# A third buffer for the latents' convolution tiles in one core's diffusion step

## The chip, the cores and the metric

The kernel runs on one core of a Trainium2 chip. The metric is the device time of one execution in microseconds. Before the change the median of three runs was 2063.11 us (2063.0 to 2068.2).

## The reference

One layer of a hybrid network is applied to 128 context tokens and to 512 latent tokens of width 1024. After a modulated norm, a token mixer computes a state-space half and a convolution half; then an expert retrieval follows. What matters here is the convolution half of the latents and the retrieval:

```python
z = h @ p["w_in"]
u, cb, cc, ch = jnp.split(z, [D_SSM, D_SSM + D_CONV, D_SSM + 2 * D_CONV], axis=-1)
y_conv = cb * short_conv(cc * ch, p["conv_w"], p["conv_b"], rows)
# ... norm per head, joined with the state-space half, y @ w_out, residual
# retrieval: per token and head 16 experts of 16384
hid = jnp.einsum("thkd,td->thk", expert_u[idx], xb).astype(jnp.float32)
act = (jax.nn.gelu(hid) * gate).astype(xb.dtype)
return jnp.einsum("thk,thkd->td", act, expert_v[idx])
```

The three matrices of the convolution (`cc`, `ch`, `cb`) are 1024 x 512 each; cut into 128 output channels they give twelve tiles of 128 x 8 x 128 floats, 512 KB each.

## The kernel before, in words

All engines run programs of their own and meet at semaphores. The 640 tokens are five blocks of 128: block 0 is the context, blocks 1 to 4 the latents. The retrieval loops over 40 groups G (a block and one of eight heads). A group has 16 rows per token: GpSimd issues one indirect gather per row (L1714; 128 tokens, 8 KB each), VectorE forms its dot product (L1540), ScalarE the gelu (L1115), VectorE the row weights (L1549, L1552), and TensorE adds the weighted rows (`add_rows`, L789). There are eight row slots: a gather waits until the matmuls of the row eight before it have ended (`v_done`). Rows go in pairs g, eight pairs to a group; VectorE computes the first dot product of a pair before it makes the weights of the pair before.

The mixer of the latents is interleaved with the eight groups of block 0. Its steps n = 8 G + g are called `latent_front(n)` on TensorE, ScalarE and VectorE, behind the row work of the pair. Steps 0 to 3 are the four matmul groups of the gate (L844) on the two halves of `wt`. Steps 4 to 27 are the convolution: tile = (n - 4) / 2, its first half (four matmuls of the eight blocks of D) in the even step and its second half in the odd one (L859, eight instruction records to a half, since each float matmul is recorded in two). Tiles come in the order cc, ch, cb for each of four slices; the steps behind them copy, multiply and convolve (ScalarE L1174, VectorE L1601 to L1610, which waits for the third tile of the slice). `zl_mm` counts the gate groups and then the tiles.

The order on TensorE in a pair is: at g = 2 the spread of the next expert numbers, at g = 5 the query projection of a later head (`query`, L738) and its scores, then `add_rows`, then `latent_front`. On ScalarE the copy of the query stands ahead of the gelu of pair 5.

All plain loads are issued by SyncE, in one program order, and each waits for what it needs before the next can be issued. `load_query(u)` (L428) brings 1 MB of query weights for one head, 1 KB of contiguous data at a time, into the one buffer `wqb`, once the query before it has been computed (`q_mm`). `load_conv_lat(n)` (L432) brings tile n into half n % 2 of `wt`, once the tile two before it (or, for the first two, the gate groups on that half) has been computed. The loop at L440 orders these: tile 0 at step 1, tile 1 at step 3, and from step 5 tile (n - 1) / 2 at each odd n to 23; at steps 5, 13, 21, 29 a query load follows. So query 3 is issued behind tile 2 and ahead of tile 3, query 4 behind tile 6 and ahead of tile 7, query 5 behind tile 10 and ahead of tile 11.

`mixc`, the first 1024 columns of `mix_r`, holds the mixer's output for the context. Its last readers are the matmuls of `out_ctx` (L700). SyncE waits for those (`zoc_mm`, L417) before it loads the latents' residual, ahead of the loop.

Of the kernel before, what the change touches and what calls it, by code (L numbers as in the profile page):

```python
# [14 lines left out]
KD = D // P  # L15
CTX = 128
LAT = 512
T = CTX + LAT
# [61 lines left out]
def build(nc, xT, condT, cols, w_mod, w_u, w_tiles, w_o, ssm, bc, dskip, skT, w_query, table, y_out, st_out, kfull):  # L80
    ctx = ExitStack()
    with ctx:
# [3 lines left out]
        def sem(name):  # L86
            return ctx.enter_context(nc.semaphore(name))

        bank = [ctx.enter_context(nc.psum_tensor(f"bank{i}", [P, 512], F32)) for i in range(8)]
# [3 lines left out]
        mix_r = sb("mix_r", [P, KD * T])  # L93
# [3 lines left out]
        def part(r, a, n):  # L97
            return r[:, a:a + n]

        hT = hT_r[:, :].rearrange("p (k t) -> p k t", k=KD)  # L100
# [47 lines left out]
        ccl = part(r2, 11264, 512)  # L148
        cvl = part(r2, 11776, 512)
        wt = part(r2, 13312, 2048).rearrange("p (a k m) -> p a k m", a=2, k=KD)  # L150
        wtc = [part(x_r, 1024 * (i + 1), 1024).rearrange("p (k m) -> p k m", k=KD) for i in range(4)] + [wt[:, i, :, :] for i in range(2)]
        rsl = part(r2, 15360, LAT)
        sql = [part(r2, 15872, LAT), part(r2, 16384, LAT)]
# [139 lines left out]
        zl_mm = sem("zl_mm")  # L293
# [46 lines left out]
        wol_in = [sem(f"wol_in{i}") for i in range(4)]  # L340
        wm_in = [sem(f"wm_in{i}") for i in range(8)]
        wtc_in = [sem(f"wtc_in{i}") for i in range(6)]
        wtl_in = [sem(f"wtl_in{i}") for i in range(2)]
        row_in = [sem(f"row_in{i}") for i in range(SLOTS)]

        NPR = TOPK // 2
# [14 lines left out]
        @block.sync  # L361
        def _(sp):
            w_mod_v = w_mod.rearrange("(k p) m -> p k m", p=P)

            def load_mod(n):

                if n >= 8:
                    sp.wait_ge(mod_mm, n - 7 if n < 10 else n - 1)
                slot = n if n < 8 else n % 2
                sp.dma_start(wms[slot], w_mod_v[:, n % KD, n // KD * 2048:(n // KD + 1) * 2048]).then_inc(wm_in[slot], 16)  # L370

            def load_conv_ctx(q):
                if q >= 6:
                    sp.wait_ge(zc_mm, q - 5)
                sp.dma_start(wtc[q % 6], w_tiles[3 * (q % 4) + q // 4]).then_inc(wtc_in[q % 6], 16)

            sp.dma_start(condr[:, :, :], condT).then_inc(ld_cond, 16)
            sp.dma_start(colv[:, :], cols).then_inc(ld_cond, 16)
            sp.dma_start(ssmv[:, :, :], ssm).then_inc(ld_ssm, 16)
            for j in range(4):  # L380
                sp.dma_start(hT[:, 2 * j:2 * j + 2, :], xT[:, 2 * j:2 * j + 2, :]).then_inc(ld_x[j], 16)
            sp.dma_start(bcs, bc).then_inc(ld_bc, 16)
            for n in range(8):
                load_mod(n)
            sp.dma_start(wu, w_u).then_inc(ld_wu, 16)
            sp.dma_start(dsk[0:NCH, :], dskip).then_inc(ld_dsk, 16)
            sp.dma_start(sk[:, :, :], skT).then_inc(ld_sk, 16)
            for n in range(8, 18):
                load_mod(n)
            sp.wait_ge(bpt_mm, 13)  # L390
            sp.dma_start(xtc, xT[:, :, 0:CTX]).then_inc(ld_xc, 16)
            sp.wait_ge(d_mm, 1)
            for q in range(4):
                load_conv_ctx(q)
            sp.wait_ge(us_mm, 2)
            for q in range(4, 6):
                load_conv_ctx(q)
            for n in range(18, 22):
                load_mod(n)
            for q in range(6, 10):  # L400
                load_conv_ctx(q)
            for n in range(22, 24):
                load_mod(n)
            for q in range(10, 12):
                load_conv_ctx(q)
            sp.wait_ge(zc_mm, 10)
            sp.dma_start(woB, w_o[:, 4:8, :, :]).then_inc(ld_wob, 16)
            sp.wait_ge(zc_mm, 12)
            for j in range(2):
                sp.dma_start(wt[:, j, :, :], w_tiles[NCONV + j]).then_inc(wtg_in, 16)  # L410
            sp.wait_ge(mod_mm, 24)
            sp.dma_start(woA, w_o[:, 0:4, :, :]).then_inc(ld_woa, 16)
            sp.wait_ge(scan_ctx, 1)
            sp.dma_start(st_out, fin[:, :, :]).then_inc(st_dma, 16)
            sp.wait_ge(scan_lat, 1)
            sp.dma_start(wqa, w_query[:, :, 0:DQ]).then_inc(ld_wq0, 16)
            sp.wait_ge(zoc_mm, 2)  # L417
            sp.dma_start(xtl, xT[:, :, CTX:T]).then_inc(ld_xl, 16)

            def load_query(u):  # L420
                if u == 1:
                    sp.wait_ge(yl_mm, 4)
                elif u <= HEADS:
                    sp.wait_ge(q_mm, u)
                else:
                    sp.wait_ge(lq_mm, 2 * (u - HEADS))
                h = u % HEADS
                sp.dma_start(wqb, w_query[:, :, h * DQ:(h + 1) * DQ]).then_inc(ld_wq, 16)  # L428

            def load_conv_lat(n):  # L430
                sp.wait_ge(zl_mm, 2 * n + 2 if n < 2 else n + 3)
                sp.dma_start(wt[:, n % 2, :, :], w_tiles[n]).then_inc(wtl_in[n % 2], 16)  # L432

            def load_out_lat(m):
                sp.wait_ge(zol_mm, m - 3)
                sp.dma_start(woA[:, m - 4, :, :], w_o[:, m, :, :]).then_inc(wol_in[m - 4], 16)

            load_query(1)
            load_query(2)
            for n in range(NPR * HEADS):  # L440
                if n in (1, 3):
                    load_conv_lat(n // 2)
                if 5 <= n < 25 and n % 2:
                    load_conv_lat((n - 1) // 2)
                if n in (34, 35, 36, 37):
                    load_out_lat(n - 30)
                if n % NPR == 5:
                    load_query(n // NPR + 3)
            for u in range(11, NQC):
                load_query(u)  # L450
                if u == 12:
                    sp.wait_ge(out_ready, 1)
                    sp.dma_start(y_out[:, :, 0:P], peer.rearrange("p (k t) -> p k t", k=KD)).then_inc(out_dma, 16)
            for b in range(1, NBLK):
                sp.wait_ge(out_ready, b + 1)
                sp.dma_start(y_out[:, :, b * P:(b + 1) * P], peer.rearrange("p (k t) -> p k t", k=KD)).then_inc(out_dma, 16)
            sp.wait_ge(out_dma, 16 * NBLK)
            sp.wait_ge(st_dma, 16)
# [3 lines left out]
        def _(pe):  # L462
            mm = nc.tensor.matmul
# [86 lines left out]
            for m in range(KS):  # L550
                for k in range(KD):
                    last = mm(bank[4][:, m * P:(m + 1) * P], wu[:, k, m * P:(m + 1) * P], hT[:, k, 0:CTX], start=(k == 0), stop=(k == KD - 1))
# [15 lines left out]
            for gq in range(4):  # L568
                last = mm(bank[3][:, gq:gq + 1], dsk[0:NCH, gq * P:(gq + 1) * P], ident[0:NCH, 0:1], start=True, stop=True)
# [3 lines left out]
            for g in range(16):  # L573
                if g >= 2:
                    pe.wait_ge(s_ev, g - 1)
                for j in range(2):
                    q = 2 * g + j
                    for r in range(2):
                        for a in range(2):
                            last = mm(bank[4 + g % 2][64 * a:64 * a + 64, (2 * j + r) * NCH:(2 * j + r + 1) * NCH],  # L580
                                      BPT[:, q, r, 64 * a:64 * a + 64], U[:, 2 * (q % NPAIR) + a, :], start=True, stop=True)
# [7 lines left out]
            for d in range(2):  # L589
                for gq in range(4):  # L590
                    for r in range(2):
                        for j in range(4):
                            q = d * NPAIR + gq * 4 + j
                            last = mm(bank[2 + d][TG * j:TG * j + TG, gq * P:(gq + 1) * P], Bd[:, r, q, :],
                                      CP[:, r, q, d:d + Q, :].rearrange("p j c -> p (j c)"), start=(r == 0), stop=(r == 1))
# [7 lines left out]
            for a in range(2):  # L603
                for s in range(Q):
                    lag0 = (Q - 1 - s) * GC
                    for j in range(4):
                        if a and s == 0 and j >= 2:
# [3 lines left out]
                        last = mm(bank[MBANK[a][j]][col32, :], esel[row, a, s % 2, :], Ksb[row, :, lag0:lag0 + P],  # L611
                                  start=(s % 2 == 0), stop=(s % 2 == 1))
# [23 lines left out]
            for i in range(4):  # L636
                for term in range(5):
                    r = (term - 1) // 2
                    for a in range(2):
                        for j in range(4):  # L640
# [4 lines left out]
                            if term == 0:  # L645
                                last = mm(out, U[:, g, 0:TG], M[:, g, :], start=True, stop=False)
                            elif term % 2:
                                last = mm(out, HH[half, 0:TG, r, 0, pr], CP[half, r, pr, 1:Q + 1, :].rearrange("p j c -> p (j c)"),
                                          start=False, stop=False)
# [185 lines left out]
            def latent_front(n):  # L835
# [13 lines left out]
                if 4 <= n < 28:  # L849
                    tile, half = (n - 4) // 2, (n - 4) % 2  # L850
                    i, r = tile // 3, tile % 3
                    if half == 0:
                        pe.wait_ge(wtl_in[tile % 2], (tile // 2 + 1) * 16)
                        if i == 0 and r < 2:
                            pe.wait_ge(sgl_ev, 3 + r)
                        if i:
                            pe.wait_ge((ccl_ev, chl_ev, cbl_ev)[r], i)
                    for k in range(4 * half, 4 * half + 4):
                        last = mm(bank[(4, 5, 7)[r]][:, :], wt[:, tile % 2, k, :], hT[:, k, CTX:T], start=(k == 0), stop=(k == KD - 1))  # L859
                    if half:  # L860
                        last.then_inc(zl_mm, 1)
                if n in (12, 18, 24, 30):
# [916 lines left out]
```

## Time and profile before

| | |
|---|---|
| median of 3 runs | 2063.11 us (2063.0 to 2068.2) |
| the profiled execution | 2061.84 us, its span 2060.0 us |
| PE, DVE, ACT, POOL busy in the span | 59%, 69%, 18%, 36% |
| gathers (L1714) | 640, 671.13 MB, 79.7% of the time of 16 DMA engines |
| TensorE on the convolution tiles (L859) | 95.1 us busy, 16.5 us idle before it for a load of a tile |

A row's times are microseconds from the start of the span. PE is TensorE (PEld its weight loads), DVE VectorE, ACT ScalarE, POOL GpSimd, SPq the queue of SyncE. "r" is the storage in which `wt`, `wqb` and the row slots lie.

### The profile page before, as it was taken

What the parts mean: (1) busy time and instruction counts of PE and PEld (TensorE: products, weight loads), DVE (VectorE), ACT (ScalarE), POOL (GpSimd) and SP (SyncE); (2) the same over time, 40 slices, a digit from 0 to 9 for tenths busy, and PEclk for the clock granted to TensorE, in tenths of its full rate; (3) what the DMA queues carried; (4) which work ended last, traced back from release to release, by engine and by line L of the source; (5) the groups of instructions that cost most, each with busy time, mean ns of one, the idle gap of its engine ahead of it and who ended that gap; (6) DMA issues with size and microseconds to landing.
All of it is one profiled execution on the core that took longest, in us unless ns stands there. A gap on an engine that the chain in (4) does not pass through costs nothing.

```text
span 2060.0 us, 24679 instructions
## 1 busy us (share of the span) xinstructions
PE 1217.8 (59%) x8810; PEld 503.6 (24%) x8810; DVE 1430.6 (69%) x3796; ACT 375.8 (18%) x832; POOL 742.5 (36%) x680
## 2 busy tenths in 40 slices
PE   4987879797986766677454334354444445444443
PEld 2675753333332322222121000020100012100001
DVE  8536546686776577666777777778767777877674
ACT  2231244111222221111121011011100111110001
POOL 5000013232443333434444444444444444444441
PEclk8998989898996777677565555565555556555555
DMA  8335349898998999999999999999999999999995
GB/s 325 126 113 183 141 174 395 328 386 325 389 401 330 369 389 413 398 405 398 393 420 419 422 419 407 414 420 416 407 415 413 420 409 413 416 415 418 414 415 216
DMA packets 125947, 746.05 MB, mean 362 GB/s; under 512 B 12080, under 2 KB 34864, under 8 KB 40320
## 3 DMA queue, kind: packets, MB, share of 16 engines
q0 software_dynamic: 92160, 671.13, 79.7%
q1 hardware_dynamic: 33664, 73.35, 10.0%
q8 instruction: 69, 1.13, 0.2%
q14 instruction: 54, 0.44, 0.1%
HBM read 741.78 MB, written 2.65 MB: 361 GB/s over the span
## 4 chain that ended last, share of the span: by engine, by line
DMA 32%; PE 31%; DVE 24%; issue 11%; ACT 2%; POOL 0%; DVEq 0%; POOLq 0%; SPq 0%; ACTq 0%
DMA r<-table,gidx 29%; DVE r L1540 7%; PE bank L789 7%; PE bank L757 6%; PE bank L859 3%; DMA r<-w_tiles 2%; PE bank L870 2%; PE bank L511 2%; DVE wgt L1552 1%; PE bank L518 1%; PE bank L738 1%; PE bank L624 1%; PE bank L806 1%; DVE i L1488 1%; DVE i L1482 1%
## 5 line engine op out<-in xcount | busy, mean ns | idle before, releaser
L1714 POOL DMA_INDIRECT r<-table,gidx x640 | 710.9, 1111 | 1163.4 <-PE bank L789 914.6
L1540 DVE CUSTOM_DVE_ANT_0 r<-r 128x1024 f32<-128x1024 f32 x640 | 780.1, 1224 | 311.9 <-DMA r<-table,gidx 295.7
L789 PE MATMUL bank<-r,wgt 128*32 128x512 f32 x2560 | 541.3, 932 | 743.9 <-DVE wgt L1552 743.8
L789 PEld LDWEIGHTS bank<-r,wgt 128*32 128x32 f32 x2560 | 61.1, 130 | 1119.7 <-DVE wgt L1552 1057.6
L1115 ACT ACTIVATE r<-r 128x2 f32<-128x2 f32 x320 | 65.1, 204 | 1072.1 <-DVE r L1540 1071.6
L757 PE MATMUL bank<-hT_r,r 128*128 128x512 f32 x256 | 119.5, 621 | 0.9 <-ACT hT_r L976 0.9
L1549 DVE TENSOR_TENSOR r<-r 128x2 f32<-128x2 f32 x320 | 50.2, 157 | 92.6 <-ACT r L1115 92.6
L859 PE MATMUL bank<-hT_r,r 128*128 128x512 f32 x192 | 95.1, 641 | 16.5 <-DMA r<-w_tiles 16.5
L1552 DVE TENSOR_TENSOR wgt<-fold,r 128x64 f32<-128x64 f32 x320 | 72.0, 225 | 11.1
L1115 ACT ACT_TABLE_LOAD x53 | 68.0, 1283 | 0.9
L757 PEld LDWEIGHTS bank<-hT_r,r 128*128 128x128 f32 x256 | 49.6, 200 | 74.3 <-issue 74.3
L870 PE MATMUL bank<-mix_r,r 128*128 128x512 f32 x128 | 60.8, 618 | 0.0
L775 PEld LDWEIGHTS bank<-r,ident 128*32 128x32 f32 x1280 | 44.3, 142 | 54.9 <-DVE r L1519 50.6
L859 PEld LDWEIGHTS bank<-hT_r,r 128*128 128x128 f32 x192 | 37.4, 203 | 75.5 <-issue 56.4
L1540 DVE DVE_READ_ACCUMULATOR2_ANT r<- 128x1 f32 x640 | 52.7, 82 | 0.0
L806 PE MATMUL bank<-ident,hT_r 128*32 128x128 f32 x1280 | 49.2, 320 | 5.7 <-ACT mix_r L1074 3.9
L1111 ACT ACT_TABLE_LOAD x40 | 51.3, 1283 | 0.7
L806 PEld LDWEIGHTS bank<-ident,hT_r 128*32 128x32 f32 x1280 | 45.4, 132 | 20.9 <-issue 10.1
L775 PE MATMUL bank<-r,ident 128*32 128x8 f32 x1280 | 47.9, 197 | 3.6 <-DVE r L1519 3.6
L1481 DVE MAX8 r<-r 128x8 f32<-128x128 f32 x80 | 19.3, 284 | 31.7 <-ACT r L1107 16.1
L475 PE MATMUL bank<-r,cond 128*32 128x256 f32 x384 | 29.2, 439 | 15.2 <-DMA r<-w_mod 15.2
L1705 POOL MEMSET r<- 128x512 f32 x1 | 0.5, 524 | 100.1 <-PE bank L580 100.1
(316 smaller groups left out, 1425.8 us busy)
## 6 DMA issues: line engine op xcount, KB each, us to landing
r<-w_mod SPq DMA_DIRECT2D x24, 1024.0 KB, 7.2
r<-w_query SPq DMA_DIRECT2D x16, 1024.0 KB, 9.3
r<-table,gidx POOLq DMA_INDIRECT x640, 10.7
r<-w_tiles SPq DMA_DIRECT2D x18, 512.0 KB, 8.3
x_r<-w_tiles SPq DMA_DIRECT2D x8, 512.0 KB, 4.5
hT_r<-xT SPq DMA_DIRECT2D x4, 640.0 KB, 5.9
y_out<-r SPq DMA_DIRECT2D x5, 512.0 KB, 24.5
r<-w_u SPq DMA_DIRECT2D x1, 2048.0 KB, 31.2
```

The source lines that it names most:

```text
L757: last = mm(bank[2 + h][:, :], wqb[:, k, h * P:(h + 1) * P], hT[:, k, CTX:T], start=(k == 0), stop=(k == KD - 1))
L775: last = mm(bank[3][TG * s:TG * s + TG, 8 * tg:8 * tg + 8], ident[:, TG * tg:TG * tg + TG], gi[:, :, 4 * s:4 * s + 4], start=True, stop=True)
L789: last = mm(bank[ACC[b % 2][h]][to:to + TG, :], wgt[:, g % 2, e, :], rows[:, k % SLOTS, D + h * 512:D + (h + 1) * 512], start=(G % HEADS = ...
L806: last = mm(bank[at[k // 4]][TG * s:TG * s + TG, (k % 4) * P:(k % 4 + 1) * P], hT[:, k, t0:t0 + TG], ident[:, :], start=True, stop=True)
L859: last = mm(bank[(4, 5, 7)[r]][:, :], wt[:, tile % 2, k, :], hT[:, k, CTX:T], start=(k == 0), stop=(k == KD - 1))
L870: last = mm(bank[OUT_BANK[m % 3]][:, :], woA[:, m % 4, k, :], mixl[:, k, :], start=(k == 0), stop=(k == KD - 1))
L1111: A(e16, top, ACT.Exp, bias=small[:, 0:1], accum_out=small[:, 1:2]).then_inc(exp_done, 1)
L1115: A(gel[:, par, 2 * g:2 * g + 2], hid[:, par, 2 * g:2 * g + 2], ACT.Gelu_apprx_tanh).then_inc(gelu_done, 1)
L1540: V.tensor_tensor_reduce(rows[:, s, 0:D], rows[:, s, 0:D], h2r[tg], 1.0, 0.0, ALU.mult, ALU.add, hid[:, par, k:k + 1]).then_inc(dot_done, 1)
L1549: wl(tt(a, a, gate[:, par, 2 * g:2 * g + 2], ALU.mult))
L1552: tt(wgt[:, g % 2, :, :], fold[:, :].rearrange("p (a m) -> p a m", a=1).broadcast_to([P, 2, TG]), a.rearrange("p (g m) -> p g m", m=1).bro ...
L1714: G_.indirect_dma_start(rows[:, k % SLOTS, :], None, table, bass.IndirectOffsetOnAxis(gidx[:, e, k:k + 1], 0)).then_inc(row_in[k % SLOTS], 16)
```

## The change

The tiles get a third place, the storage of `mixc`, and three semaphores. Tile n goes to place (n + 2) % 3, so tile 0 goes to the new place, without a wait, and tiles 1 and 2 to the halves of `wt`. Each later tile waits for the tile three before it. In SyncE's loop every load is called one tile earlier: tile 0 before step 1, tile 1 at step 1, tile 2 at step 3, and tile (n + 1) / 2 at each odd n from 5 to 21. TensorE reads tile n from its place and waits on its semaphore.

```diff
+        wtl = [wt[:, 0, :, :], wt[:, 1, :, :], part(mix_r, 0, 1024).rearrange("p (k m) -> p k m", k=KD)]
...
-        wtl_in = [sem(f"wtl_in{i}") for i in range(2)]
+        wtl_in = [sem(f"wtl_in{i}") for i in range(3)]
...
             def load_conv_lat(n):
-                sp.wait_ge(zl_mm, 2 * n + 2 if n < 2 else n + 3)
-                sp.dma_start(wt[:, n % 2, :, :], w_tiles[n]).then_inc(wtl_in[n % 2], 16)
+                if n:
+                    sp.wait_ge(zl_mm, 2 * n if n < 3 else n + 2)
+                slot = (n + 2) % 3
+                sp.dma_start(wtl[slot], w_tiles[n]).then_inc(wtl_in[slot], 16)
...
-                if n in (1, 3):
-                    load_conv_lat(n // 2)
-                if 5 <= n < 25 and n % 2:
-                    load_conv_lat((n - 1) // 2)
+                if n in (0, 1, 3):
+                    load_conv_lat((n + 1) // 2)
+                if 5 <= n < 23 and n % 2:
+                    load_conv_lat((n + 1) // 2)
...
-                        pe.wait_ge(wtl_in[tile % 2], (tile // 2 + 1) * 16)
+                        pe.wait_ge(wtl_in[(tile + 2) % 3], (tile // 3 + 1) * 16)
...
-                        last = mm(bank[(4, 5, 7)[r]][:, :], wt[:, tile % 2, k, :], hT[:, k, CTX:T], start=(k == 0), stop=(k == KD - 1))
+                        last = mm(bank[(4, 5, 7)[r]][:, :], wtl[(tile + 2) % 3][:, k, :], hT[:, k, CTX:T], start=(k == 0), stop=(k == KD - 1))
```

## Rows read from the trace of the kernel before

**Rows 1.** Chain of waits, 240 to 560 us: start, duration, what (x instructions).
```profile
356.73 22.08 DMA r<-w_tiles
378.85 6.31 PE bank L859 x8
...
466.16 25.12 DMA r<-w_tiles
491.32 6.40 PE bank L859 x8
```
**Rows 2.** Timeline of PE: start, duration, line, x instructions, [idle before, releaser].
```profile
372.51 1.93 PE L789 MATMUL bank<-r,wgt 128*32 128x512 f32 x8 [1.64 <-DVE wgt L1552]
...
438.45 3.70 PE L859 MATMUL bank<-hT_r,r 128*128 128x512 f32 x8
...
478.23 1.02 PE L789 MATMUL bank<-r,wgt 128*32 128x512 f32 x5
```
**Rows 3.** DMA issues begun in 345:347, 356:357.5, 455:458, 466:467: count, size, us to landing.
```profile
r<-w_query SPq DMA_DIRECT2D x1, 1024.0 KB, 29.5
...
r<-w_tiles SPq DMA_DIRECT2D x1, 512.0 KB, 22.1
...
r<-w_query SPq DMA_DIRECT2D x1, 1024.0 KB, 31.0
r<-w_tiles SPq DMA_DIRECT2D x1, 512.0 KB, 8.7
...
r<-w_tiles SPq DMA_DIRECT2D x1, 512.0 KB, 25.1
```
**Rows 4.** Timeline of SyncE's issues, 230 to 560 us.
```profile
346.13 0.65 SPq L428 DMA_DIRECT2D r<-w_query  x1
...
456.56 0.55 SPq L428 DMA_DIRECT2D r<-w_query  x1
```
**Rows 5.** Windows: stretch, length, busy per engine, clock, DMA share, GB/s.
```profile
380.00:390.00 10.00, 10.00 (x28) 3.51 (x30) 3.49 (x8) 0.17 (x1) 1.87 (x2) 0.79 0.45 165
490.00:520.00 30.00, 28.21 (x107) 12.95 (x108) 11.43 (x36) 5.04 (x9) 8.41 (x8) 0.89 0.68 243
540.00:600.00 60.00, 59.07 (x253) 24.13 (x246) 41.42 (x107) 9.20 (x22) 25.96 (x22) 1.00 1.01 408
600.00:660.00 60.00, 36.25 (x171) 14.39 (x169) 40.69 (x98) 15.36 (x28) 21.52 (x17) 0.74 0.89 341
1000.00:2060.00 1060.00, 460.10 (x3301) 116.28 (x3299) 780.12 (x2156) 144.14 (x349) 450.84 (x406) 0.53 0.99 406
```
**Rows 6.** Timeline of PE after short and longer waits.
```profile
413.57 1.94 PE L789 MATMUL bank<-r,wgt 128*32 128x512 f32 x8 [4.28 <-DVE wgt L1552]
415.44 5.09 PE L859 MATMUL bank<-hT_r,r 128*128 128x512 f32 x8
...
609.66 1.07 PE L789 MATMUL bank<-r,wgt 128*32 128x512 f32 x8 [2.12 <-DVE wgt L1552]
```
**Rows 7.** Timeline of DVE: row weights of steps 11, 27, 28, and the multiplication behind tile 11.
```profile
378.39 0.23 DVE L1552 TENSOR_TENSOR wgt<-fold,r 128x64 f32<-128x64 f32 x1
...
484.73 0.22 DVE L1552 TENSOR_TENSOR wgt<-fold,r 128x64 f32<-128x64 f32 x1
...
488.91 0.23 DVE L1552 TENSOR_TENSOR wgt<-fold,r 128x64 f32<-128x64 f32 x1
502.38 0.69 DVE L1610 TENSOR_TENSOR mix_r<-r,bank 128x512 f32<-128x512 f32 x1 [13.25 <-PE bank L859]
```
**Rows 8.** Waits of DVE, 500 to 660 us: total, times, longest.
```profile
DVE r L1540 <- DMA r<-table,gidx: 11.9, 8, 3.1
```
**Rows 9.** Query 2's issue in 293:294; a dot product in DVE's timeline.
```profile
r<-w_query SPq DMA_DIRECT2D x1, 1024.0 KB, 27.9
...
326.98 1.23 DVE L1540 CUSTOM_DVE_ANT_0 r<-r 128x1024 f32<-128x1024 f32 x1 [1.26 <-DMA r<-table,gidx]
```
**Rows 10.** Timeline of PE: the matmuls of query 5.
```profile
506.81 3.73 PE L738 MATMUL bank<-hT_r,r 128*128 128x128 f32 x32
```

## The prediction

> **What bounds the kernel now.** I read the page first: its lines and its slices show three engines and the DMA all busy, so no share of the span decides anything. The chain of waits comes next, cut to the stretch in which the changed loads run. It is mostly TensorE work, with two long pieces that are a load of a convolution tile [rows 1]: 22.08 us up to 378.85 and 25.12 us up to 491.32. Behind each stand eight matmuls of 6.31 and 6.40 us. Eight such matmuls at the full clock take 3.6 us [rows 2], so the engine had also lost its clock.
>
> Third, the timeline of TensorE tells how long it stood still [rows 2]. Before the first load it is free at 372.51 + 1.93 = 374.44 and waits 4.41 us; before the second it is free at 478.23 + 1.02 = 479.25 and waits 12.07 us. The loop order in the code says which tiles these are: tile 3 (step 10) and tile 11 (step 26, the last). The other ten tiles cause no wait.
>
> Fourth, the DMA issues say why these two [rows 3]. Tile 3 took 22.1 us and tile 11 took 25.1 us to land; tile 10, issued 10 us before tile 11, took 8.7 us. What the two late ones share is what SyncE issued just ahead of them: a query load [rows 4]. Query 3, issued at 346.13, lands at 346.13 + 29.5 = 375.6, and tile 3 lands 3.2 us after it. Query 5, issued at 456.56, lands at 487.6, and tile 11 3.7 us after it. So both tiles stand in line behind a slow query load. Tile 10 stood just ahead of query 5 and was not late, under the same gathers.
>
> Last, the windows: the DMA engines fall idle behind each stall and hardly elsewhere in this stretch [rows 5]. Their share is 0.45 at 380 to 390 and 0.68 at 490 to 520, but 1.01 at 540 to 600 and 0.99 for the last 1060 us. The rest of the kernel is bound by gathers that are chained to the earlier ones, so a gather that starts sooner here is a gather that ends sooner at the end, as long as the DMA engines are free for it.
>
> **The change, part by part.** It adds a 4 KB per partition view in storage whose last reader is long waited for by SyncE, one semaphore, and no instruction but for one wait taken away: twelve tile loads and 192 matmuls before and after. Whether a weight tile lies in one place or another shows in no row as a difference between tiles; I take zero.
>
> *Order on SyncE's queue.* Each program point that issued tile n now issues tile n+1, with the same condition; tile 0 goes out with no condition behind query 2. At step 5, tile 3 now waits for tile 0's matmuls and goes out ahead of query 3; tile 4 takes the place behind it. At step 21, tile 11 goes out ahead of query 5, and no tile stands behind that. Query 3 waits as long as before: the wait ahead of it is the same one, under another tile's number.
>
> *Stall 1 goes.* Tile 3 is issued just ahead of query 3, near 346, and, by the 8.7 us of a tile ahead of a query, lands near 355; TensorE wants it at 374.44. The engine came out of short waits then and ran its eight row matmuls in 1.93 instead of 1.0 us [rows 2], so this half starts at the low clock: 5.09 us, the time of eight such matmuls after a cold start [rows 6]. It ends at 379.53 instead of 385.16: 5.6 us. Bounds: 4.4 if it takes the 6.31 us again; 6.3 if it runs at 3.6 us, because then the next row weights, ready at 378.39 + 0.23 [rows 7], end the wait. I take 5.6. Next in line is tile 4, behind query 3, so at 378.85 like tile 3 before; it is wanted near 385.1, after two row steps and half of tile 3. Cover: 6.3 us.
>
> *Stall 2 goes.* Tile 11 is issued with tile 8's end and lands 8.7 us later, some 14 us before use. Its first half would run 479.25 to 482.88. What is late next is VectorE's row weights for step 27, ready at 484.73 + 0.22 [rows 7]: a TensorE wait of 2.3 us in place of 12.07. Row matmuls to 486.2, second half to 489.8; the weights of step 28 are ready at 489.14. VectorE's multiplication that now starts at 502.38, after 13.25 us of waiting, can start at 489.9: 12.5 us. If the clock fell in that 2.3 us, the two groups would cost 1.94 + 5.09 instead of 1.0 + 3.6, and 10.1 us remain; after a wait of 2.12 us it had not fallen [rows 6], so I take 12.5.
>
> *The gathers.* Everything on TensorE and VectorE behind 502 moves forward by 12.5 us, but the DMA engines had only 0.32 x 30 = 9.6 us idle between 490 and 520 [rows 5]. So the rows run 2.9 us behind the shifted work. From 540 to 600 the DMA is full and cannot catch up, and VectorE already waits for rows there, 11.9 us in 8 waits from 500 to 660 [rows 8]. At 600 to 660 the share is 0.89, 6.6 us idle, and the debt ends. So 0 to 2.9 us of the gain are lost; nothing in the rows prefers an end, and I take 1.5. At stall 1 the idle 5.5 us of 380 to 390 covers the 5.6.
>
> *The opening.* Tile 0 is issued some 22 us sooner, but behind query 2, which lands 27.9 us after 293 [rows 9]; so it lands about when it did. Tile 1 then follows at once, where the old order issued it near 327. That puts 0.52 MB before the rows for which VectorE waits at 326.98 [rows 9]: at 408 GB/s up to 1.3 us. The gather in question had begun long before; I take 0.4, from bounds of 0 and 1.3.
>
> **Sum.** 5.6 + 12.5 - 1.5 - 0.4 = 16.2 us. The profiled execution took 2061.84 us (span 2060.0 and 1.84 around it), so 2045.6 for its like; the median of the runs is 1.27 above it, so 2046.9. With all bounds good: 6.3 + 12.5 = 18.8, 2044.3. With all bad: 4.4 + 10.1 - 2.9 - 1.3 = 10.3, 2052.8.
>
> **Rivals.**
>
> *The lateness is the gathers' and not the query's.* Then tile 11, issued near 450.4 on the shifted clock, would need its 25.1 us again and land at 475.5, against a wish at 473.6 (479.25 - 5.6): a wait of 1.9 us, and up to 2.8 us for the lost clock. Against it: tile 10 in 8.7 us beside query 5 [rows 3]. For it: both late tiles fell into a full DMA. Gain 16.2 - 1.9 to 4.7, so 2049 to 2051.6. The Trainium skill (DMA: Bandwidth & Descriptors, Queues, rings and completion order) speaks for it: it says that a later transfer on one ring may complete before an earlier one, so that completion is not first in, first out. By that rule alone a tile need not wait for the query, and putting it in front would buy little; the same section also says that descriptors are taken up in ring order, and the 3.2 and 3.7 us between query and tile agree with that half.
>
> *A query becomes the late load.* TensorE wants query 5 at 506.81 [rows 10] less 12.5 and 5.6, so at 488.7. It is issued near 450.9 and takes 31.0 us: 481.9, a margin of 6.8 us. If the denser gathers stretch it by a third it lands at 492, and the wait and the clock cost 3.5 to 6 us: 2050.5 to 2053. For it: query loads are the slowest on this queue. Against it: they were measured in a full DMA already.
>
> *The gathers bind from here to the end and swallow all.* The DMA's share after 1000 is 0.99. If the idle DMA at 490 to 520 were made up for later whatever happens, the time would stay at 2063. Against it: a gather is issued only when row matmuls have freed its slot, so all later ones move with this stretch, and a share of 0.99 leaves 11 us in 1060 for making up anything.
>
> *Slower.* One mechanism: the starved query, grown. With no idle DMA left, query 5 would have to land 16.2 + 6.2 = 22.4 us after 488.7, so 60 us after its issue, twice the 31.0 seen. It costs anything only from 37.8 us on. Then 2069.5 or more.
>
> **How the numbers follow.** Forecast 0.81: 2046.9, with 2044 to 2050 as its own range. Gathers' lateness 0.05; late query 0.05; swallowed 0.07; slower 0.02. The range 2042.5 to 2053 takes in all bounds of the terms, the first two rivals, and 1.5 us on the low side for the spread of runs; swallowed and slower stay out. About 0.3% (6.2 us) can be told from no change: faster 0.90 (the forecast and the first two rivals, less 0.01), same 0.08, slower 0.02.
>
> **What would show it.** In the profile after: no wait for tile loads on the convolution line (16.5 us now); tile 3 and tile 11 landing in about 9 us, tile 4 in some 22; tile 3's first half near 5 us and tile 11's near 3.6; TensorE's next wait behind tile 11 for row weights, about 2 us; the query's margin at step 29; and the DMA's share at 475 to 495 without the hole. I am wrong if tile 11 still takes 25 us, if a wait for a query of over 1 us stands on TensorE, or if the waits are gone and the span has lost less than 10 us.

## The result and the profile after

The changed kernel takes 2051.42 us in the median of 6 runs (2044.25 to 2057.76), the kernel before 2065.38 in 6 runs (2063.0 to 2068.2; three of them are those that the forecast started from): ratio 0.9941, 95% interval 0.9924 to 0.9959, so 12.2 us (8.5 to 15.7); the two medians themselves lie 14.0 us apart, inside that interval. Forecast were 2046.9 us and a gain of 16.2. The profiled execution took 2044.25 us, its span 2042.5. Lines stand three further down than before (L859 is L862, L789 L792, L738 L741, L1552 L1555, L1610 L1613, L432 L435), but L428 is L429.

Chain of waits of the kernel after, 240 to 560 us (start, duration, what), at the two places of [rows 1]:
```profile
372.45 1.93 PE bank L792 x8
374.38 4.86 PE bank L862 x8
...
479.08 1.86 PE bank L792 x8
480.95 4.48 PE bank L862 x8
```
No load of a tile is left in it. In the waits of PE, 240 to 600 us (in all, times, longest), the two waits for tiles are gone, and those for row weights are longer; there were 29.9 us in 13 of these before:
```profile
PE bank L792 <- DVE wgt L1555: 38.9, 17, 10.3
PE bank L809 <- ACT mix_r L1077: 3.9, 1, 3.9
PE bank L747 <- ACT r L1093: 3.8, 8, 0.5
...
```
Timeline of PE, kernel after, at both places (columns as in [rows 2]):
```profile
372.45 1.93 PE L792 MATMUL bank<-r,wgt 128*32 128x512 f32 x8 [1.38 <-DVE wgt L1555]
374.31 4.93 PE L862 MATMUL bank<-hT_r,mix_r 128*128 128x512 f32 x8
...
479.08 1.86 PE L792 MATMUL bank<-r,wgt 128*32 128x512 f32 x8 [2.13 <-DVE wgt L1555]
480.88 4.55 PE L862 MATMUL bank<-hT_r,r 128*128 128x512 f32 x8
...
489.89 3.73 PE L741 MATMUL bank<-hT_r,r 128*128 128x128 f32 x32
```
Tile 3's first half starts 4.5 us sooner and takes 4.93 us; the half in step 27 starts right behind the row matmuls, but these waited 2.13 us for their weights and ran slow, 1.86 and then 4.55 us in place of 1.0 and 3.6. Query 5 is not waited for. Timeline of SyncE's issues, kernel after (start, duration):
```profile
289.40 0.54 SPq L429 DMA_DIRECT2D r<-w_query  x1
289.99 0.83 SPq L435 DMA_DIRECT2D mix_r<-w_tiles  x1
312.28 12.15 SPq L435 DMA_DIRECT2D r<-w_tiles  x2
345.71 0.33 SPq L435 DMA_DIRECT2D mix_r<-w_tiles  x1
346.08 0.55 SPq L429 DMA_DIRECT2D r<-w_query  x1
...
436.25 14.34 SPq L435 DMA_DIRECT2D r<-w_tiles  x2
450.63 43.58 SPq L429 DMA_DIRECT2D r<-w_query  x2
```
The order is the planned one: tile 3 at 345.71 ahead of query 3, tile 11, the second of the two issues from 436.25 on, just ahead of query 5 at 450.63. The DMA issues begun in 450 to 452 give tile 11's landing, 8.4 us where it was 25.1 in [rows 3]:
```profile
r<-w_query SPq DMA_DIRECT2D x1, 1024.0 KB
r<-w_tiles SPq DMA_DIRECT2D x1, 512.0 KB, 8.4
```
Windows of the kernel after (stretch, length, busy per engine, clock, DMA share, GB/s), as in [rows 5]:
```profile
380.00:390.00 10.00, 10.00 (x38) 4.41 (x35) 3.43 (x8) 0.60 (x1) 4.82 (x4) 1.00 0.99 369
480.00:490.00 10.00, 10.00 (x33) 3.67 (x26) 6.14 (x12) 0.20 (x1) 4.78 (x4) 0.87 1.00 393
490.00:520.00 30.00, 25.24 (x109) 10.97 (x108) 24.43 (x66) 8.62 (x16) 9.48 (x9) 0.95 0.98 386
```
The holes of the DMA, 0.45 and 0.68, are 0.99 and 0.98; between 480 and 490, where the slow matmuls lie, the granted clock is 0.87. The multiplication that ended 13.25 us of waiting [rows 7] waits 2.26, in DVE's timeline behind the weights of step 28:
```profile
482.99 0.23 DVE L1555 TENSOR_TENSOR wgt<-fold,r 128x64 f32<-128x64 f32 x1
485.47 0.69 DVE L1613 TENSOR_TENSOR mix_r<-r,bank 128x512 f32<-128x512 f32 x1 [2.26 <-PE bank L862]
```
What the profile shows beside the plan is the opening. Timeline of PE, kernel after, steps 4 and 5:
```profile
326.90 1.06 PE L792 MATMUL bank<-r,wgt 128*32 128x512 f32 x8 [2.83 <-DVE wgt L1555]
...
328.86 3.60 PE L862 MATMUL bank<-hT_r,mix_r 128*128 128x512 f32 x8
...
338.47 1.20 PE L792 MATMUL bank<-r,wgt 128*32 128x512 f32 x8 [1.26 <-DVE wgt L1555]
339.61 2.08 PE L851 MATMUL bank<-r,ones 128*128 128x512 f32 x2
341.47 4.20 PE L862 MATMUL bank<-hT_r,mix_r 128*128 128x512 f32 x8
```
and the same two steps in the kernel before:
```profile
328.60 1.06 PE L789 MATMUL bank<-r,wgt 128*32 128x512 f32 x8 [1.55 <-DVE wgt L1552]
...
330.56 3.60 PE L859 MATMUL bank<-hT_r,r 128*128 128x512 f32 x8
...
340.18 1.06 PE L789 MATMUL bank<-r,wgt 128*32 128x512 f32 x8 [1.26 <-DVE wgt L1552]
...
342.13 3.60 PE L859 MATMUL bank<-hT_r,r 128*128 128x512 f32 x8
```
The wait ahead of step 4 grew from 1.55 to 2.83 us, and step 5 ran partly at the low clock.

**Where the time went.** Every gather is released by the row matmuls of an earlier step, so the starts of the gathers (GpSimd's timeline) time each stretch. Below, per profiled run: the start of gather 0; from there to the gather that step 6 releases; the stretch with stall 1 (release of step 10 to that of 11); the one with stall 2 (26 to 28); from step 28 to gather 100; gather 0 to 100; and gather 100 to the last. All us; the two kernels first, then the experiments below. Some expectations count to the start of step 6's row matmuls instead, 1.9 us ahead of the gather that they release (55.9 for 57.78 in the kernel before).
```
           start    to 6  10-11  26-28  28-g100  to g100  g100-639
before    289.73   57.78  11.72  24.16   107.73   322.12   1413.76
after     286.15   61.31   5.85  13.17   107.82   308.87   1412.98
b_again   294.94   57.45   9.13  23.52   107.74   318.57   1413.05
b_extra   288.95   62.03  10.67  24.08   108.29   325.54   1415.90
b_swap    288.88   57.43   6.22  13.18   108.25   305.81   1412.31
b_q8k     288.83   58.67   5.92  13.48   107.80   306.05   1413.14
a_again   289.09   61.74   5.98  13.18   107.74   308.77   1416.59
a_third   294.42   58.81   5.30  11.52   108.26   305.00   1418.72
a_late0   288.88   61.69   5.97  13.19   107.73   308.73   1413.51
a_late1   293.41   57.51   6.13  13.17   107.73   305.32   1415.39
a_q8k     291.18   58.21   5.81  13.18   107.72   305.63   1416.44
a_both    293.73   57.89   5.99  13.19   107.73   305.53   1413.67
```
Between before and after: stall 1 gives 11.72 - 5.85 = 5.87 us, stall 2 gives 24.16 - 13.17 = 10.99, the opening takes 61.31 - 57.78 = 3.53, and with 0.08 lost in the stretches between, 13.25 remain at gather 100. The rest of this pair's 17.6 us is 3.58 from where gather 0 happened to start and 0.78 from the tail. Both differ between executions of one kernel by more than that: gather 0 starts at 286.15, 289.09 and 294.42 in three runs of the changed kernel, and the tail takes 1412.98 to 1418.72.

### The profile page after: what moved, and what is told of

Same layout as the page of the kernel before. It is cut to its first block, busy times and chain, and to the rows that moved or that the text cites. A ratio compares the mean times of both kernels' runs of the same rounds, so it can differ in the third digit from the quotient of the medians.

```text
span 2042.5 us, 24679 instructions
## 1 busy us (share of the span) xinstructions
PE 1213.0 (59%) x8810; PEld 499.2 (24%) x8810; DVE 1430.0 (70%) x3796; ACT 375.8 (18%) x832; POOL 742.9 (36%) x680
## 4 chain that ended last, share of the span: by engine, by line
PE 31%; DMA 29%; DVE 26%; issue 11%; ACT 2%; POOL 0%; DVEq 0%; POOLq 0%; SPq 0%; ACTq 0%
DMA r<-table,gidx 29%; DVE r L1543 8%; PE bank L792 7%; PE bank L760 5%; PE bank L862 2%; PE bank L873 2%; PE bank L514 2%; DVE wgt L1555 1%; PE bank L741 1%; PE bank L521 1%; PE bank L809 1%; PE bank L627 1%; DVE r L1511 1%; DVE i L1491 1%; DVE i L1485 1%
## 5 line engine op out<-in xcount | busy, mean ns | idle before, releaser
L792 PE MATMUL bank<-r,wgt 128*32 128x512 f32 x2560 | 542.8, 932 | 746.0 <-DVE wgt L1555 721.6
L792 PEld LDWEIGHTS bank<-r,wgt 128*32 128x32 f32 x2560 | 61.5, 131 | 1122.2 <-DVE wgt L1555 1034.5
L760 PE MATMUL bank<-hT_r,r 128*128 128x512 f32 x256 | 118.6, 617 | 0.9 <-ACT hT_r L979 0.9
L1552 DVE TENSOR_TENSOR r<-r 128x2 f32<-128x2 f32 x320 | 50.0, 156 | 85.1 <-ACT r L1118 85.1
L1555 DVE TENSOR_TENSOR wgt<-fold,r 128x64 f32<-128x64 f32 x320 | 72.0, 225 | 11.1
L760 PEld LDWEIGHTS bank<-hT_r,r 128*128 128x128 f32 x256 | 49.3, 198 | 73.3 <-issue 73.3
L862 PE MATMUL bank<-hT_r,r 128*128 128x512 f32 x128 | 60.6, 616 | 0.0
L1114 ACT ACTIVATE r<-r,small 128x16 f32<-128x16 f32 x40 | 12.3, 308 | 119.4 <-DVE pos L1504 119.4
```

The costliest lines, as they stand in the source:

```text
L760: last = mm(bank[2 + h][:, :], wqb[:, k, h * P:(h + 1) * P], hT[:, k, CTX:T], start=(k == 0), stop=(k == KD - 1))
L792: last = mm(bank[ACC[b % 2][h]][to:to + TG, :], wgt[:, g % 2, e, :], rows[:, k % SLOTS, D + h * 512:D + (h + 1) * 512], start=(G % HEADS = ...
L862: last = mm(bank[(4, 5, 7)[r]][:, :], wtl[(tile + 2) % 3][:, k, :], hT[:, k, CTX:T], start=(k == 0), stop=(k == KD - 1))
L1114: A(e16, top, ACT.Exp, bias=small[:, 0:1], accum_out=small[:, 1:2]).then_inc(exp_done, 1)
L1552: wl(tt(a, a, gate[:, par, 2 * g:2 * g + 2], ALU.mult))
L1555: tt(wgt[:, g % 2, :, :], fold[:, :].rearrange("p (a m) -> p a m", a=1).broadcast_to([P, 2, TG]), a.rearrange("p (g m) -> p g m", m=1).bro ...
```

## Experiments

Theories on the stalls: the queries' loads, which move in 1 KB pieces, hold up the tile behind them (mine, Q in the expectations), against lateness that comes from the dense gathers (the rival, G). On the opening: tile 1 sent at step 1 (T), against tile 0 sent behind query 2 (O), against chance.

**a_again**, the changed kernel once more, and **b_q8k**, the kernel before with the query weights laid out so that each partition's 8 KB are contiguous; the order of loads stays.
```diff
-            sp.dma_start(wqa, w_query[:, :, 0:DQ]).then_inc(ld_wq0, 16)
+            sp.dma_start(wqa, w_query[:, 0, :, :]).then_inc(ld_wq0, 16)
...
-                sp.dma_start(wqb, w_query[:, :, h * DQ:(h + 1) * DQ]).then_inc(ld_wq, 16)
+                sp.dma_start(wqb, w_query[:, h, :, :]).then_inc(ld_wq, 16)
...
-    out["w_query"] = a["w_query"][0].reshape(KD, P, -1).transpose(1, 0, 2)
+    out["w_query"] = a["w_query"][0].reshape(KD, P, HEADS, DQ).transpose(1, 2, 0, 3)
```


> The changed kernel once more, for its spread and a second profile. Theory S (the gain in this stretch is fixed, and what differs between executions lies ahead of it or in the clock): the two waits for tiles are gone in this profile too, step by step the row gathers run 5 to 7 us ahead of the kernel before behind tile 3 and a further 10 to 13 us ahead behind tile 11, counted from the start of the first gather, and the executions differ by their start of the gathers or by a few matmul groups at the low clock. Rival R (a stall comes back in some executions): a profile with a total near 2052 to 2056 shows a wait for a tile or a query of 5 us or more again. Time 2046 to 2056; ratio to the kernel before 0.992 to 0.995.

> The kernel before, two buffers and the old order, with one thing changed: the query weights are laid out so that a load of one head reads 8 KB in one piece per partition, where it read eight pieces of 1 KB. Theory Q (a tile is late because it stands behind a query load whose 1 KB pieces get little of the DMA engines beside gathers of 8 KB pieces): queries 3 and 5 land in 6 to 13 us instead of 29.5 and 31.0, tiles 3 and 11 land in under 13 us, the two waits for tiles (16.5 us) go without any third buffer, and the time falls by 14 to 18 us or more, to 2047 to 2051. Rival G (the gathers alone make loads late in a full DMA): tiles 3 and 11 still take over 18 us, the waits stay above 10 us in sum, and the time falls by less than 5 us.

Measured: a_again 2050.40 us (2044.72 to 2058.39, 6 runs), ratio 0.9935 (0.991 to 0.996), with the same losses in the opening and at step 27. b_q8k 2046.32 us (2042.81 to 2053.57), ratio 0.9916 (0.9893 to 0.9939), with no third buffer: tile 11, still issued behind query 5, lands 8.1 us after its issue, and PE waits for no tile. In b_q8k's timeline of SyncE's issues and its DMA issues of 460 to 484 us:
```profile
450.20 0.49 SPq L428 DMA_DIRECT2D r<-w_query  x1
459.80 0.33 SPq L432 DMA_DIRECT2D r<-w_tiles  x1
...
r<-w_tiles SPq DMA_DIRECT2D x1, 512.0 KB, 8.1
```
So the rival falls: the gathers are as dense as in the changed kernel and the tile is in time. The queues of the DMA say why (packets, MB, share). Kernel before, 460 to 484 us, query 5 and tile 11 under way:
```profile
q0 software_dynamic: 1129, 8.22, 83.3%
q1 hardware_dynamic: 1123, 1.51, 17.9%
```
and b_q8k, 346.5 to 356.5 us, query 3 under way:
```profile
q0 software_dynamic: 317, 2.33, 60.1%
q1 hardware_dynamic: 287, 1.57, 38.7%
```
The gathers (q0) and the plain loads (q1) get packet for packet, 1129 to 1123 and 317 to 287. A plain load with 1.3 KB to a packet (1.51 MB / 1123) beside gathers with 7.3 KB thus moves 18% of their bytes (1.51 / 8.22); with 5.5 KB it moves two thirds (1.57 / 2.33). The Trainium skill (DMA: Bandwidth & Descriptors, Queues, rings and completion order) says that an engine takes turns between the queues by whole packets; the counts agree.

**a_q8k**, the changed kernel with that layout (the same three lines).

> The changed kernel with that layout of the query weights too. Theory Q: no tile and no query was waited for any more, so beside the kernel with the layout alone the third buffer brings nothing: equal within 3 us, both 14 to 20 us below the kernel before. If the third buffer has a worth of its own (a tile that is late for another reason), this one is faster than the layout alone by over 5 us.

Measured: 2047.47 us (2040.12 to 2051.72), ratio 0.991 (0.9888 to 0.9933); to gather 100 it takes 305.63 us, b_q8k 306.05. With fast queries the third buffer adds nothing that these runs can tell. The opening costs little here too, though tile 1 goes out at step 1: PE waits 0.36 us ahead of step 4, and step 6 is at 58.21.

**a_late0**, the changed kernel with tile 0 held to step 1, as before.
```diff
-                if n:
-                    sp.wait_ge(zl_mm, 2 * n if n < 3 else n + 2)
+                sp.wait_ge(zl_mm, max(2 * n, 2) if n < 3 else n + 2)
```


> The changed kernel with one part undone: tile 0 is held back until step 1 of the latents' matmuls, where it was issued before the change; all other tiles keep the new order and the third buffer. Theory O (the early tile 0 takes transfer time from the first rows; the rows of the first five steps came 1.8 us later against the first gather): these rows come back, the wait of VectorE for rows before step 5 falls by 1 to 2 us, and the time is 1 to 4 us below the changed kernel, the upper end if the clock of TensorE does not dip at step 5. Rival (the opening was a chance of that one execution): no difference beyond 1 us, and step 5 as late after the first gather as in the changed kernel.

Measured: 2053.17 us (2047.32 to 2055.16), ratio 0.9942 (0.9924 to 0.9961); step 6 at 61.69, and PE still waits 2.62 us ahead of step 4. The early tile 0 is not what the opening costs.

**a_late1**, the changed kernel with tile 1 held until the second half of the gate is done; tile 0 stays early.
```diff
-                    sp.wait_ge(zl_mm, 2 * n if n < 3 else n + 2)
+                    sp.wait_ge(zl_mm, 4 if n < 3 else n + 2)
```


> The changed kernel with one other part undone: tile 1 is held back until step 3 of the latents, where it was issued before the change; tile 0 goes out at once, and the rest is as changed. Theory T (tile 1, now issued at step 1, carries its 0.52 MB between the rows of steps 3 to 5; they come later, TensorE waits over 2.5 us and takes steps 4 and 5 at the low clock): the row matmuls of step 6 begin 56 to 57 us after the first gather instead of 59.5 and 59.9 in the two profiles of the changed kernel, and the time is 2 to 4 us below it, 2046 to 2049. Rival (the opening of the one profile of the kernel before was a lucky one, and nothing in the order of tiles matters): 59 to 60 us again, and no difference beyond 1 us.

Measured: 2046.55 us (2045.51 to 2050.83, 6 runs), ratio 0.9929 (0.991 to 0.9948). The intervals of its ratio and of the changed kernel's overlap, so the time does not tell them apart; the trace does. Step 6 is at 57.51, as in before; in PE's timeline of a_late1, the wait ahead of step 4 is 1.38 us and both steps run at the full clock:
```profile
332.00 1.07 PE L792 MATMUL bank<-r,wgt 128*32 128x512 f32 x8 [1.38 <-DVE wgt L1555]
...
333.96 3.60 PE L862 MATMUL bank<-hT_r,mix_r 128*128 128x512 f32 x8
...
343.58 1.07 PE L792 MATMUL bank<-r,wgt 128*32 128x512 f32 x8 [1.26 <-DVE wgt L1555]
...
345.54 3.60 PE L862 MATMUL bank<-hT_r,mix_r 128*128 128x512 f32 x8
```

**b_extra**, the kernel before with one more, unused load of 512 KB behind tile 0 at step 1, where the change sends tile 1.
```diff
+                if n == 1:
+                    sp.dma_start(part(mix_r, 0, 1024).rearrange("p (k m) -> p k m", k=KD), w_tiles[1]).then_inc(extra_in, 16)
...
+            sp.wait_ge(extra_in, 16)
```


> The kernel before with one load added that nobody uses: 512 KB of a tile into the free storage, issued right behind tile 0 at step 1. It adds only the suspected cost of the opening. Theory T: the row matmuls of step 6 begin 59 to 60 us after the first gather instead of 55.9; the two waits for tiles stay, about as long; the time is 2 to 5 us above the kernel before. Rival: 0.5 MB cost at most their own transfer time, 1.3 us, step 6 begins at 57.2 or less and the time is within 1.5 us.

Measured: step 6 at 62.03, 4.3 to 4.6 us later than in the two runs of the kernel before. In its timeline of PE the clock falls at step 4:
```profile
329.02 1.94 PE L793 MATMUL bank<-r,wgt 128*32 128x512 f32 x8 [2.84 <-DVE wgt L1556]
...
332.75 4.87 PE L863 MATMUL bank<-hT_r,r 128*128 128x512 f32 x8
```
The time is 2062.68 us (2054.26 to 2073.03), ratio 1.001 (0.9989 to 1.0031): 4 us of the opening are not resolved in it. That 512 KB at this place delay the opening is shown by the trace alone.

**b_swap**, the kernel before with queries 3 to 5 sent one tile later; no buffer, no layout changed.
```diff
-                if n % NPR == 5:
+                if n % NPR == (7 if n < 24 else 5):
```


> The kernel before, two buffers, with queries 3, 4 and 5 issued one odd step later, behind tiles 3, 7 and 11 instead of ahead of them; nothing else. Theory Q (the tile is late because of the query in front of it): tiles 3 and 11 land in 8 to 10 us, both waits for tiles go without a third buffer and without another layout, and row matmuls behind tile 11 run 16 to 17 us ahead of the kernel before, counted from the first gather; but query 5, issued some 10 us later and still 31 us long, lands 2 to 4 us after TensorE wants it, so a wait for a query of 2 to 4 us stands at step 29 and the whole gain is 11 to 15 us. Rival G (any load is late in a full DMA): the waits for tiles stay.

Measured: 2051.22 us (2043.24 to 2061.91, 12 runs), ratio 0.996 (0.994 to 0.998). Both stalls are gone, 6.22 and 13.18 us. Query 5, issued at 459.82 in place of 456.56, is the late load now, by very little, in the timelines of PE and PEld:
```profile
489.65 3.84 PE L738 MATMUL bank<-hT_r,r 128*128 128x128 f32 x32 [0.36 <-DMA r<-w_query]
...
489.65 3.65 PEld L738 LDWEIGHTS bank<-hT_r,r 128*128 128x128 f32 x32 [1.19 <-DMA r<-w_query]
```
So it was the order in SyncE's line that made tiles 3 and 11 late, and one line takes both stalls away. To gather 100 this run is as good as any, but over whole runs the swap gave 8 us (4 to 12) beside a_late1's 15 (11 to 19). Its twelve times, in the order in which they were taken, lie by turns at 2043.24 to 2049.95 and at 2052.49 to 2061.91, and the profile is of the lowest. Whether query 5 came later in the higher ones isn't known.

**b_again**, the kernel before once more, run once.

> The kernel before once more, for a second profile. Theory T: the row matmuls of step 6 begin 55 to 57 us after the first gather, as in the first profile (55.9); tiles 3 and 11 land in 20 to 26 us with waits of 4 and 12 us. If it begins at 59 us or later, the opening differs from one execution to the next and is no effect of the change.

Measured: 2062.83 us. Stall 1 takes 9.13 us of the stretch where it took 11.72: PE waits 2.84 us for tile 3, not 4.41, in its timeline:
```profile
382.16 5.29 PE L859 MATMUL bank<-hT_r,r 128*128 128x512 f32 x8 [2.84 <-DMA r<-w_tiles]
```
The size of stall 1 is itself different from run to run.

**a_both**, the changed kernel with tile 1 held and the contiguous query weights (the edits of a_late1 and a_q8k), and **a_third**, the changed kernel a third time.

> The changed kernel with both repairs: tile 1 held until the second half of the gate is done (as in a_late1), and the query weights laid out so that each load reads 8 KB at a time (as in a_q8k). If the two losses are separate (the opening's 3.5 to 4 us against the first gather, and the slow queries), gather 100 is 305 to 306 us behind gather 0, as in each of the two alone where the other's loss had little left, no wait for a tile or query stands on TensorE, step 6 is released 57 to 58 us behind gather 0, and the time is 2045 to 2047.5. If a denser opening is what the faster queries cost (step 6 at 58.2 to 58.7 in both kernels with that layout), step 6 stays at 58 or above and the time is no lower than in either alone. A total below 2043 would say that the end also gains, which no theory here has.

> The changed kernel once more, on the same chip as a_both: 2050 to 2052, ratio to the kernel before 0.992 to 0.996; against its first gather, gather 100 at 308.5 to 309 us and step 6 at 61 to 62 us, as in both earlier runs. Were the opening's loss chance and not the early tile 1, step 6 should fall to 57.5 to 58 in some run; this is the fourth one that has it issued at step 1.

Measured: a_both 2048.27 us (2044.93 to 2052.24), ratio 0.9922 (0.9901 to 0.9943), step 6 at 57.89, gather 100 at 305.53: no better than either alone, and its 2048.27 lies above the 2045 to 2047.5 expected. a_third 2052.77 us (2046.5 to 2054.38), ratio 0.9934 (0.9913 to 0.9955). Its opening was expected at 61 to 62 and is 58.81, and gather 100 at 305.00 was expected at 308.5 to 309. PE's timeline of a_third:
```profile
334.32 1.06 PE L792 MATMUL bank<-r,wgt 128*32 128x512 f32 x8 [2.64 <-DVE wgt L1555]
...
336.27 3.60 PE L862 MATMUL bank<-hT_r,mix_r 128*128 128x512 f32 x8
...
345.89 1.06 PE L792 MATMUL bank<-r,wgt 128*32 128x512 f32 x8 [1.26 <-DVE wgt L1555]
...
347.85 3.60 PE L862 MATMUL bank<-hT_r,mix_r 128*128 128x512 f32 x8
...
484.69 1.06 PE L792 MATMUL bank<-r,wgt 128*32 128x512 f32 x8 [2.13 <-DVE wgt L1555]
485.69 3.70 PE L862 MATMUL bank<-hT_r,r 128*128 128x512 f32 x8
```
The waits are those of the other runs, 2.64 us at step 4 and 2.13 at step 27, but the clock fell after neither. So the opening has two parts. In the first run of the changed kernel, step 4 releases its gather 42.60 us behind gather 0 in place of 40.72, at the full clock: 1.9 us of late rows; by step 6, with step 5 slow, it is 3.5. In a_third it is 1.0 at step 4 (41.74) and still 1.0 at step 6. The late rows come with tile 1 at step 1 behind a slow query 2: PE waits 2.6 to 2.8 us ahead of step 4 in the four runs that have it so and in b_extra, and 1.4 to 1.7 us in before, b_again, b_swap and a_late1. The lost clock came with them in three of those four runs and in b_extra. It also came once without them: in b_q8k, after waits of 1.07 and 1.26 us, the row matmuls of step 5 took 1.60 us. That the wait makes the loss likelier is thus argued from few runs. My expectation had put all of it down to the tile, as if it came each time, and that was wrong.

## Why the prediction was off by 4.5 us

**What held.** What bound was read rightly: two tiles behind a query. Both waits went, no query was waited for, the late load at step 27 was row weights, and the gain survived to the last gather. The rival that the lateness is the gathers' is refuted by b_q8k and b_swap (that a later load may be done before an earlier one, which the prediction set on its side, shows at neither place: in the kernel before, tiles 3 and 11 landed 3.2 and 3.7 us behind their queries), the late query by the missing wait at 489.89, swallowed and slower by the ratio.

**Stall 1**: 5.6 forecast, 5.87 found, with the half at 4.93 us where I took 5.09.

**Stall 2, the step that failed on the clock.** "After a wait of 2.12 us it had not fallen [rows 6], so I take 12.5": the wait came out at 2.13 us (2.3 forecast), and the clock fell in it in the profiled run, where 10.99 us were left, near the bound of 10.1. In a_third it didn't fall, and 24.16 - 11.52 = 12.64 were left. Both ends of the bound were right; one row of one execution was no ground to choose the upper one. Of the nine profiled runs that have no stall there, eight lost the clock (row matmuls of 1.49 to 1.94 us after a wait of 2.13 or 2.14 us, 2.60 in b_q8k), and only a_third kept it.

**The gathers' debt**: 1.5 taken from 0 to 2.9. From step 28 to gather 100 it is 107.73 before and 107.82 after, and 107.7 to 108.3 in all runs, whatever the stretch ahead gained. So nothing was lost that can be seen.

**The opening, the step that was mis-sized.** "I take 0.4, from bounds of 0 and 1.3": 3.53 us in the profiled run, 3.9 to 4.0 in a_again and a_late0, 1.0 in a_third. The bound counted the bytes of tile 1 against a single gather and left out what a longer wait on PE does: its clock. The late rows alone came to 1.9 us in the profiled run, over the bound of 1.3. Nor did tile 1 follow tile 0 at once: it went out at 312.28, 22 us behind it. Two rows in DVE's timeline after show the rows themselves late:
```profile
325.28 1.22 DVE L1543 CUSTOM_DVE_ANT_0 r<-r 128x1024 f32<-128x1024 f32 x1 [2.52 <-DMA r<-table,gidx]
...
331.05 1.23 DVE L1543 CUSTOM_DVE_ANT_0 r<-r 128x1024 f32<-128x1024 f32 x1 [2.22 <-DMA r<-table,gidx]
```
Their counterparts in the kernel before waited 1.26 us [rows 9] and 1.75:
```profile
332.45 1.23 DVE L1540 CUSTOM_DVE_ANT_0 r<-r 128x1024 f32<-128x1024 f32 x1 [1.75 <-DMA r<-table,gidx]
```
In one profile of each, a_late1 takes this cost away and b_extra brings it into the kernel before.

**The sum.** Mean over runs against gather 0: the opening 57.6 before (2 runs), 60.9 with tile 1 early (4 runs), -3.3 us; from step 6 to step 28 it is 155.1 in the three runs with the stalls (156.61, 153.38, 155.22) and 139.1 in those four (139.74, 139.29, 139.31, 137.93), +16.0. Together 12.7 us, where the ratios of the changed kernel's three sets of runs say 12.2, 13.4 and 13.6. The forecast's 16.2 lacked the opening. In the first pair stall 2 gave 1.5 us less than forecast and the debt took 1.4 less; that these two errors cancel is luck, and so the opening, 3.5 for 0.4, is what the sum shows.

**The level.** The median under the forecast, 2063.11, came from three runs within 5 us. With the later ones the same kernel spreads from 2053.98 to 2071.28, with medians of 2065.38 (those three among them), 2064.88, 2060.88 and 2064.1 in four sets. A single time of either kernel is good to some 8 us, and only the ratios, and the stretches counted from gather 0, bear on a gain of 12. Of the 4.5 us the opening is about 3; the rest can't be told from this spread.

## What to carry to other kernels

When a load is late, look first at the load issued just ahead of it and at its piece size: pieces as long as the gathers' (three changed lines) or a swap in the issue order took away here the stalls that a third buffer did. Over whole runs the layout gave 17 us (13 to 22), the swap 8 (4 to 12) and the third buffer 12 (8.5 to 15.7). Sending a load sooner is not free where the DMA is full: price it at the place where it goes out, with the clock that a longer wait there may lose. A short wait on TensorE after which the clock fell in some rows and held in others gets both prices in the forecast, not the one of a single row.

## Unexpected of the hardware

The same wait, at the same place of the same program, left TensorE at the full clock in one execution and not in another: 2.13 us at step 27 gave row matmuls of 1.86 us in the kernel after and 1.06 in a_third, the only one of nine to keep it. A wait of 2.83 us ahead of step 4 left it (1.06 us), and it fell in the next step after 1.26 us of waiting. The Trainium skill (TensorE: Matmul & The Clock Gate, Part 1: The HAM clock gate) says of the start of a kernel that the number of slow matmuls varies between runs of it; these runs show the like in the middle of one.

Gather 0, which is issued ahead of every tile that was moved, starts between 286.15 and 294.94 us in the twelve profiled runs, and the last 539 gathers take 1412.31 to 1418.72 us. These runs do not show either going with the kernel; what sets them stays open.
